# A two-layer decoder trunk on eight cores: token rows loaded from ScalarE's queue, squares of latent chunks added by GpSimd, and the first weight block in two pieces

**Profiler page.** The page is one execution under the profiler, slowest core; times in us unless marked ns, Lnnn a source line. Parts: engine busy times, 40 slices in busy tenths (PEclk is TensorE's granted clock), DMA queues, the critical chain, the costliest instruction groups (busy, mean ns, idle before and its releaser), DMA issues.

```text
span 620.9 us, 9109 instructions; the slowest of 8 cores (613.9 to 620.9 us)
## 1 busy us (share of the span) xinstructions
PE 591.8 (95%) x3436; PEld 461.4 (74%) x3436; DVE 338.5 (55%) x651; ACT 324.3 (52%) x641; POOL 164.4 (26%) x193
## 2 busy tenths in 40 slices
PE   5999899999999998999999998998989999999996
PEld 4788899999999876888888887998973333443631
DVE  3694645788698755645745645645540152654121
ACT  4565877787787736655645544746550212333100
POOL 0580000032112462740921912234341021110000
PEclk9999799999999999999999999999999999999999
DMA  8996788966666430103213024699999999999996
GB/s 216 319 288 194 230 240 262 295 203 207 206 200 207 137 106 1 69 0 94 77 32 105 35 67 138 198 307 325 306 302 321 338 316 305 332 333 315 329 336 210
DMA packets 37947, 131.94 MB, mean 212 GB/s; under 512 B 4240, under 2 KB 4496, under 8 KB 37904
## 3 DMA queue, kind: packets, MB, share of 16 engines
q1 hardware_dynamic: 37904, 131.37, 67.5%
HBM read 130.83 MB, written 0.52 MB: 212 GB/s over the span
## 4 chain that ended last, share of the span: by engine, by line
PE 71%; DMA 12%; ACT 7%; DVE 6%; issue 2%; POOL 1%; SPq 0%; DVEq 0%; ACTq 0%
PE bank L1736 16%; PE bank L2116 10%; PE bank L1740 8%; PE bank L1757 6%; PE bank L1759 6%; PE bank L1758 6%; PE bank L2101 4%; DMA raw_a<-in_wo 3%; DMA raw_c<-in_wob 3%; PE bank L2105 2%; PE bank L2013 2%; DMA raw_a<-in_ckv 2%; DMA xk_raw<-in_xk 2%; ACT high_a L748 2%; DMA raw_a<-in_qup 1%
## 5 line engine op out<-in xcount | busy, mean ns | idle before, releaser
L1161 DVE TENSOR_TENSOR low_a<-raw_a,high_a 128x1024 fp32r<-128x1024 f32 (+1 forms) x110 | 130.6, 1201 | 75.4 <-ACT high_a L748 74.6
L748 ACT ACTIVATE high_a<-raw_a 128x1024 fp32r<-128x1024 f32 (+1 forms) x116 | 114.7, 1004 | 56.0 <-DMA raw_a<-in_wo 25.0
L1736 PE MATMUL bank<-xq,high_a 128*128 128x384 f32 x320 | 95.8, 366 | 0.0
L1740 PE MATMUL bank<-xq,low_a 128*128 128x192 f32 x320 | 78.2, 255 | 0.0
L1736 PE MATMUL bank<-qn,high_a 128*128 128x384 f32 x256 | 74.2, 361 | 3.7 <-POOL low_a L661 3.7
L1740 PE MATMUL bank<-qn,low_a 128*128 128x192 f32 x256 | 62.1, 252 | 1.0 <-DVE qn L1161 1.0
L1740 PEld LDWEIGHTS bank<-xq,low_a 128*128 128x128 f32 x320 | 61.8, 194 | 0.0
L1736 PEld LDWEIGHTS bank<-xq,high_a 128*128 128x128 f32 x320 | 60.9, 191 | 0.2 <-issue 0.2
L1757 PE MATMUL bank<-high_a,c_hi 128*128 128x512 f32 x128 | 50.7, 396 | 1.1 <-DVE kr_l L1161 1.1
L1736 PEld LDWEIGHTS bank<-qn,high_a 128*128 128x128 f32 x256 | 47.4, 188 | 4.1 <-issue 4.1
L1759 PE MATMUL bank<-high_a,c_lo 128*128 128x512 f32 x128 | 49.9, 390 | 0.0
(11 more groups left out here) (295 smaller groups left out, 1219.4 us busy)
## 6 DMA issues: line engine op xcount, KB each, us to landing
raw_a<-in_gate SPq DMA_DIRECT2D x32, 512.0 KB, 4.8
raw_a<-in_wo SPq DMA_DIRECT2D x32, 512.0 KB, 6.2
raw_c<-in_bin SPq DMA_DIRECT2D x31, 512.0 KB, 8.7
raw_b<-in_bin SPq DMA_DIRECT2D x30, 512.0 KB, 9.5
raw_c<-in_wob SPq DMA_DIRECT2D x22, 512.0 KB, 15.3
raw_a<-in_qup SPq DMA_DIRECT2D x12, 512.0 KB, 5.0
raw_b<-in_kvw SPq DMA_DIRECT2D x10, 512.0 KB, 8.2
raw_b<-in_wob SPq DMA_DIRECT2D x10, 512.0 KB, 17.8
```

The lines of the kernel that those rows point to most:

```text
L748: return nc.scalar.activation(dst, src, ACT.Copy)
L1161: return nc.vector.tensor_tensor(dst, src, high.bitcast(F32), ALU.subtract)
L1736: return nc.tensor.matmul(dst[:, 0:2 * WIN].rearrange("p (a w) -> p a w", a=2), w_hi[:, cols], both, start=first, stop=last)
L1740: return nc.tensor.matmul(dst[:, 0:WIN], w_lo[:, cols], highs, start=False, stop=False)
```

**Old kernel.**

| | us |
|---|---|
| median of three runs | 622.46 |
| lowest, highest | 619.77, 624.58 |
| the profiled execution, time | 622.72 |
| its span (core 7, the slowest; the others from 613.9) | 620.9 |
| TensorE busy in the span | 591.8 (95%) |
| VectorE, ScalarE, GpSimd busy | 338.5, 324.3, 164.4 |
| mean granted TensorE clock of core 7 | 0.995 |

**Reference program.**

```python
def rms_norm(x, g):
    xf = x.astype(jnp.float32)
    y = xf * lax.rsqrt(jnp.mean(xf * xf, axis=-1, keepdims=True) + EPS)
    return (y * g.astype(jnp.float32)).astype(x.dtype)

def mla_mixer(h, cos, sin, w_in, g_qa, w_q_up, g_kva, w_kv_up, g_qn, g_kn, w_o):
    B, S, _ = h.shape
    proj = h @ w_in
    c_q, c_kv, k_rope, gate = jnp.split(
        proj, [MLA_Q_LORA, MLA_Q_LORA + MLA_KV_LORA, MLA_Q_LORA + MLA_KV_LORA + MLA_ROPE], axis=-1)
    q = (rms_norm(c_q, g_qa) @ w_q_up).reshape(B, S, MLA_HEADS, MLA_QK)
    kv = (rms_norm(c_kv, g_kva) @ w_kv_up).reshape(B, S, MLA_HEADS, MLA_NOPE + MLA_V)
    ...
    o = dense_causal_attention(q, k, v).reshape(B, S, MLA_WIDTH)
    return (o * jax.nn.silu(gate)) @ w_o
...
# x (1, 512, 2048) f32; a_w_in (2048, 3136); both latents are 512 wide
x = x + mla_mixer(rms_norm(x, a_norm[i]), ...)
```

**Change tried.** Four things change. The token rows are issued by ScalarE on its own DMA queue, two at a time, and the squares are taken in another order (none in the query-latent stage, but two after the latents; the last two at gate 5). GpSimd adds the four squared chunks of a latent, so that TensorE sums one tile where it summed four, for the key latents once, after query chunk 1. The first `ckv` block comes in two pieces, its first 128 columns ahead of the first input part; the three products of that chunk come first. The gains come by ScalarE's queue, and the first two latent copies come ahead of the split of the fourth `cq` block.

```diff
-SQUARES_AFTER = {13: 2, 17: 2, 21: 2, 26: 1, 27: 1, 31: 1, 32: 1, 35: 1, 37: 1}
-SQUARED_AT_KEY = {15: 2}
-SQUARED_AT_CQ = {1: 6}
-SQUARED_AT_GATE = {0: 8, 2: 10, 4: 12}
+SQUARED_AT_KEY = {14: 2}
+SQUARED_AT_CQ = {}
+SQUARED_AT_GATE = {0: 6, 2: 8, 4: 10, 5: 12}
@@ SyncE
-                sp.dma_start(raw(r, width), io[name][i]).then_inc(ld[plan.slot[r]], 16)
                 if r == 0:
-                    sp.dma_start(gains[:, :], io["gains"]).then_inc(s_gains, 16)
-                if r in XK_AFTER:
+                    sp.dma_start(raw(0, width)[:, 0:P], io[name][i][:, 0:P]).then_inc(ld_b[PIECE], 16)
+                    sp.dma_start(xk_raw[:, 0:1, :], io["xk"][0][:, 0:S]).then_inc(ld_b[0], 16)
+                    sp.dma_start(raw(0, width)[:, P:width], io[name][i][:, P:width]).then_inc(ld[0], 16)
+                else:
+                    sp.dma_start(raw(r, width), io[name][i]).then_inc(ld[plan.slot[r]], 16)
...
-                for _ in range(SQUARES_AFTER.get(r, 0)):
-                    load_squares()
@@ GpSimd
+            def added(squares, signal):
+
+                for c in range(1, KL):
+                    pool.wait_ge(signal, c + 1)
+                    ins = nc.gpsimd.tensor_tensor(squares[:, 0, :], squares[:, 0, :], squares[:, c, :], ALU.add)
+                    if c < KL - 1:
+                        link(ins)
+                ins.then_inc(signal, 1)
+
+            added(sq_c, s_sqc)
             factors(F_X, P, 2)
+            added(cq_sq, s_cqsq)
@@ ScalarE
+            nc.scalar.dma_start(gains[:, :], io["gains"]).then_inc(s_gains, 16)
...
+            def load_squares(first):
+
+                if first:
+                    act.wait_ge(s_xsq, first)
+                for q in range(first, first + SQ_RING):
+                    name, i = SQUARES[q]
+                    nc.scalar.dma_start(sq_raw[q % SQ_RING][:, :], io[name][i]
+                                        ).then_inc(ld_b[XK_UNITS + XQ_UNITS + q % SQ_RING], 16)
...
+                    squared[0] += SQ_RING
+                    if squared[0] < len(SQUARES):
+                        load_squares(squared[0])
...
-            splits(1)
+            act.wait_ge(ld_b[PIECE], 16)
+            copy(high(0)[:, 0:P], raw(0, P))
...
+            key_input_high(0)
             for k in range(KD):
                 splits(k + 1)
...
+                    load_squares(0)
...
             splits(unit("cq", 3))
-            input_squares(4)
-            splits(unit("cq", KL))
...
-            for j in range(KL):
-                latents_high(j)
+            latents_high(0)
+            latents_high(1)
+            splits(unit("cq", KL))
+            latents_high(2)
+            latents_high(3)
             rotary_halves()
+            input_squares(4)
@@ VectorE
+            dve.wait_ge(s_xh, 1)
+            rest(low(0)[:, 0:P], raw(0, P), high(0)[:, 0:P])
+            key_input_low(0)
...
-            input_mean()
             for j in range(KL):
                 latents_low(j)
...
                 if j == 1:
                     latent_mean()
+                    input_mean()
@@ TensorE
-            def token_sums(dst, squares):
-
-                for t in range(2):
-                    for c, v in enumerate(squares):
-                        mm = nc.tensor.matmul(dst[:, t:t + 1], v[:, t * OWN:t * OWN + P], ones[:, 0:1],
-                                              start=c == 0, stop=c == len(squares) - 1)
+            def token_sums(dst, squares, step, tiles):
+
+                for t in range(tiles):
+                    mm = nc.tensor.matmul(dst[:, t:t + 1], squares[:, t * step:t * step + P], ones[:, 0:1],
+                                          start=True, stop=True)
                 mm.then_inc(s_sum, 1)
...
+                pe.wait_ge(s_xh, 1)
+                nc.tensor.matmul(latent_bank(0)[:, :], high(0)[:, 0:P], xk_hi[:, 0, :], start=True, stop=False)
+                pe.wait_ge(s_xl, 1)
+                nc.tensor.matmul(latent_bank(0)[:, :], low(0)[:, 0:P], xk_hi[:, 0, :], start=False, stop=False)
+                nc.tensor.matmul(latent_bank(0)[:, :], high(0)[:, 0:P], xk_lo[:, 0, :], start=False, stop=False)
+                chunks = [(latent_bank(j), slice(j * P, (j + 1) * P)) for j in range(1, KL)]
                 pe.wait_ge(s_hi, 1)
...
-                if j < 2:
-                    latent_sums(2 * j)
-                    latent_sums(2 * j + 1)
+                if j == 1:
+                    pe.wait_ge(s_sqc, KL + 1)
+                    token_sums(sums_bank, sq_c[:, 0, :], P, TT)
...
-                    pe.wait_ge(s_cqsq, KL)
+                    pe.wait_ge(s_cqsq, KL + 1)
                     pe.wait_ge(s_tab, TAB_PARTS)
-                    token_sums(bank[3], [cq_sq[:, c, :] for c in range(KL)])
+                    token_sums(bank[3], cq_sq[:, 0, :], OWN, 2)
```

More of the change, by code:

```diff
@@ L90 @@
 SQ_RING = 2
+PIECE = XK_UNITS + XQ_UNITS + SQ_RING
 SQUARES = [("xw", i) for i in range(4)] + [("xs", i) for i in range(2 * TT)]
-SQUARES_AFTER = {13: 2, 17: 2, 21: 2, 26: 1, 27: 1, 31: 1, 32: 1, 35: 1, 37: 1}
-SQUARED_AT_KEY = {15: 2}
-SQUARED_AT_CQ = {1: 6}
-SQUARED_AT_GATE = {0: 8, 2: 10, 4: 12}
+SQUARED_AT_KEY = {14: 2}
+SQUARED_AT_CQ = {}
+SQUARED_AT_GATE = {0: 6, 2: 8, 4: 10, 5: 12}
 XK_AFTER = {0: 0, 1: 1, 2: 2, 4: 3, 5: 4, 6: 5, 8: 6, 10: 7, 12: 8}
@@ L529, in load_plain @@
                 sp.dma_start(plain(unit_of(v)), io[name][i]).then_inc(ld_b[v % RING], 16)
[L531 to L541, removed]
             for r, (name, i) in enumerate(plan.src):
@@ L547, in _ @@
                 width = CKV_W if name == "ckv" else UW
-                sp.dma_start(raw(r, width), io[name][i]).then_inc(ld[plan.slot[r]], 16)
                 if r == 0:
-                    sp.dma_start(gains[:, :], io["gains"]).then_inc(s_gains, 16)
-                if r in XK_AFTER:
+                    sp.dma_start(raw(0, width)[:, 0:P], io[name][i][:, 0:P]).then_inc(ld_b[PIECE], 16)
[3 more added lines that the diff above has]
+                    sp.dma_start(raw(r, width), io[name][i]).then_inc(ld[plan.slot[r]], 16)
+                if r and r in XK_AFTER:
                     n = XK_AFTER[r]
@@ L762, in split @@
                 width = CKV_W if name == "ckv" else UW
-                copy(high(r)[:, 0:width], raw(r, width)).then_inc(s_hi, 1)
+                first = 0 if r else P
+                copy(high(r)[:, first:width], raw(r, width)[:, first:width]).then_inc(s_hi, 1)
             def splits(end):
@@ L770, in _ @@
             squared = [0]
+            def load_squares(first):
[5 more added lines that the diff above has]
+                                        ).then_inc(ld_b[XK_UNITS + XQ_UNITS + q % SQ_RING], 16)
             def input_squares(end):
                 while squared[0] < end:
[L775 to L782, removed]
+                    for q in range(squared[0], squared[0] + SQ_RING):
+                        act.wait_ge(ld_b[XK_UNITS + XQ_UNITS + q % SQ_RING], 16 * (q // SQ_RING + 1))
+                        name, i = SQUARES[q]
+                        sums = ss_w if name == "xw" else ss_k
+                        v = sq_raw[q % SQ_RING][:, :]
+                        nc.scalar.activation(v, v, ACT.Square,
+                                             accum_out=sums[:, i // 2, i % 2:i % 2 + 1]).then_inc(s_xsq, 1)
+                    squared[0] += SQ_RING
+                    if squared[0] < len(SQUARES):
+                        load_squares(squared[0])
             def out_ready(n):
@@ L808, in query_input_high @@
                 ins.then_inc(s_xh, 1)
+            key_input_high(0)
             for k in range(KD):
                 splits(k + 1)
-                if k in XK_PARTS:
+                if k and k in XK_PARTS:
                     key_input_high(XK_PARTS.index(k))
@@ L1180, in split @@
                 if name == "ckv":
-                    rest(low(r)[:, 0:LORA], raw(r, LORA), high(r)[:, 0:LORA])
+                    first = 0 if r else P
+                    rest(low(r)[:, first:LORA], raw(r, LORA)[:, first:LORA], high(r)[:, first:LORA])
                     rest(high(r)[:, CKV_W:CKV_W + ROPE], raw(r, CKV_W)[:, LORA:CKV_W],
@@ L1232, in query_mean @@
             def query_mean():
-                dve.wait_ge(s_sum, KL + 1)
+                dve.wait_ge(s_sum, 2)
                 nc.vector.scalar_tensor_tensor(out=q_eps[:, :], in0=bank[3][:, 0:2], scalar=1.0 / LORA,
@@ L1256, in latent_mean @@
             def latent_mean():
-                dve.wait_ge(s_sum, KL)
+                dve.wait_ge(s_sum, 1)
                 nc.vector.tensor_scalar(lat_mean[:, :], sums_bank[:, 0:TT], 1.0 / LORA, None,
@@ L1790, in halves @@
                 return lambda k: (v[:, k, :].rearrange("p (a w) -> p a w", a=2), v[:, k, 0:WIN])
[L1792 to L1798, removed]
-            def first_row():
+            def first_row():
+                pe.wait_ge(s_xh, 1)
[4 more added lines that the diff above has]
```

(9 more changed lines are left out.)

**Estimate beforehand.** TensorE was taken as the bound where the change acts. Gains of 6.0 and 1.3 us, less 3.5 if the clock falls, gave 3.8 us with the fall or 7.3 without; predicted 617.5 us, range 612.5 to 621.5.

**Outcome.** Slower: a run takes 0.89% more time than it did.

The changed kernel took 628.58 us (median of 8 runs, 625.85 to 630.51), the kernel before 623.3 us in 8 runs beside it (619.77 to 625.98): a ratio of 1.0089, 95% interval 1.0056 to 1.0122. It is slower by 5.3 us. The forecast was 617.5 us, with a range that ended at 621.5.

A forecast was written before the change was run, and what follows sets the result against it.

The forecast's parts named there:

- may take a little: Gate stage: ScalarE's DMA issues there were said to take a little of the gain; no size given.
- a way to a slower kernel: Gate stage: ScalarE's loads and late squares delay query joins a microsecond each, clock stays low, 629 us; over 1% slower 0.04.
- The new bank wait: Query latents: TensorE waits about 2.4 us for the first query chunk's bank; clock falls again, about two chances in three.
- the third chunk's start: Query latents: third query chunk starts at 73.4 us instead of 79.4, 6.0 us gained.
- the sums as 0.9 and 0.5 us: Query latents: four one-column matmuls instead of sixteen leave about 0.9 us; query sums go from 1.84 to about 0.5.
- The forecast gain of 3.8 us with the fall: Query latents: 6.0 us gained, 1.3 later, 3.5 lost again if the clock falls; 7.3 us without the fall.
- The wait for the squares: Query latents: TensorE's 2.36 us wait for ScalarE's latent squares, followed by half clock that cost about 3.5 us.
- nothing at the front: Front: first products start a little sooner, but row 2 is held by an input piece; no gain counted.
- later stages shift along: After the query latents: later stages follow TensorE and shift along with it; no size of their own.

**Why the prediction was wrong.**

**The main cause of the loss is one new wait, in the gate stage.** The change moved the last two token-row squares from gate 4 to gate 5, right behind gate 4's own two, whose end ScalarE must await before it can issue the last rows. ScalarE's `q_g` (a query times its gain, the next thing that TensorE needs from it) comes behind these squares. TensorE waited 8.4 us for it on the slowest core and 2.3 to 6.0 us on the others (median 4.6; at most 1.3 before), then worked at the 1.2 GHz level for some microseconds: from `q_g`'s product to the rotary sums it took 17.6 us (median) instead of 15.5. On the slowest core the stretch from the query latents' sums to the rotary keys' sums grew by 9.9 us: 8.2 for this wait, 2.0 for the half clock, 0.7 for a wait for a joined query, 0.3 of small differences, less 1.3 that the shorter sums gave. By medians of the cores the stretch grew from 49.6 to 57.6 us, on a kernel slower by 5.3 us; a second new wait, of 0.2 to 2.0 us for a split on the other seven cores, lies at gate 2, where ScalarE stood 0.2 to 1.5 us for a row block on the same cores. With the last pair alone moved to gate 6, on a chip of lower clock, the stretch went back from 56.2 to 50.7 us (49.7 in the kernel before there), and the median span of cores 4 to 7 from 640.3 to 634.0 us (633.1 before), with no overlap of the executions.

**The wait has two parts, and on most cores the smaller is the one that is easier to see.** On the slowest core ScalarE issued the rows at 117.7 us and stood at their squares from 124.3; they landed at 126.2 and 130.1, so that 4.7 of the 8.4 us are landing waits. On the other cores these were 0.3 to 2.4 us, and the larger part, 2.0 to 3.6 us, was ScalarE's own work ahead of `q_g`: the two squares (2.1 us), a split and a copy. When the changed kernel was measured again, one core had no landing wait and TensorE still waited 3.56 us. With the pair left at gate 5 and its rows issued two gates earlier, the wait for `q_g` had a median of 1.1 us, but there the squares of gate 4 were gone from this place too. No run changes the landing or the work alone.

**The step that failed** is the one that put ScalarE's work in the gate stage at almost nothing: its issues "may take a little". It counted the cost of issuing (0.9 us for two; 0.82 measured) and neither the two squares that now stand ahead of `q_g` nor the landing of their rows. In its place the runs showed the wait of 8.4 us (2.3 to 6.0 on the other cores) and 2 us of half clock behind it. The numbers for the landing stood in the trace of the kernel before: its row loads took 6.9 us (median) and up to 11.0 us to land, and its last pair was issued at 107.2 and 110.6 us for squares at 118.6. The change left 6.5 us. The forecast had a way to a slower kernel, at 629 us, with a chance of 0.04 for over 1% slower, near the measured 628.6; but it had a microsecond lost at each query join, not one wait of eight. That the number agrees is luck.

**Right in its mechanism: the query latents, on the core they were read from.** The new bank wait was forecast as 2.4 us and took 2.42, the third chunk's start as 73.4 us and was 72.8 (79.3 before), the sums as 0.9 and 0.5 us and took 0.95 and 0.50, and the clock fell to half after the wait. The forecast gain of 3.8 us with the fall counts the 1.3 us of the query latents' shorter sums. To the start of these sums it is 2.5 us, and 3.5 were measured (94.12 to 90.63); to their end it is 3.8, and 4.8 were measured (95.82 to 90.99).

**Mis-sized: that gain on the others.** The median of the cores gained only 2.3 us to the start of these sums. The wait for the squares, 2.36 us on the core that was read, was 0.4 to 2.8 us on the others, and on one of them (behind a wait of 1.12 us) the clock hadn't fallen at all before the change, though it had on another behind 0.43 us; after the change it fell on all eight. The forecast took the slowest core's row for all.

**Right: nothing at the front.** Row 2 of the first weights (counted from 0) started 0.45 us sooner on the slowest core, and the query chunks at the same median, 60.5 us.

**Right, but on one chip hidden in the time of the slowest core: that later stages shift along.** In the first measurement they did: from the rotary sums to the end both kernels took 472 us within 0.7. On the chip where both kernels were measured again, cores 4 to 7 came to the rotary sums 7.8 us later with the changed kernel and were done 7.2 us later. Cores 0 to 3 there, at a granted clock of about 0.94, came to these sums 5.4 us later and were done only 1.7 us later, so that the time of the slowest core was 648.3 us against 646.9, inside the scatter. The Trainium skill, page "TensorE: Matmul & The Clock Gate", section "Seeing it yourself", tells of a peak-current limit that holds a whole die at 13/16 of the clock while three or more cores run dense matmuls. The granted 0.81 to 0.82 of most cores from 20 to 40 us, with TensorE busy throughout, agrees on these chips; the first measurement, at 1.00 in such windows on all eight cores, doesn't.

**Open.** What the wait is worth on a chip that holds its clock was not measured by taking it away there: all runs without it came to chips of the low clock. How it divides into landing and work is read from traces, not from a run that takes one away. Why cores 0 to 3 lose less than cores 4 to 7 on the chip of the repeated measurement isn't shown.

**What to carry to other kernels.**

Before an operation moves in an in-order engine's program, take two distances from the trace: from the load's issue (and from what the issue itself must wait for) to the use, and the longest landing of such loads in that stretch. Then add up the engine's own work between its last slack and what the bottleneck engine awaits from it: two pairs of squares at neighbouring gates are 4.2 us of work ahead of one small copy, landed or not. With a ring of two buffers, "one step later for the squares" is also "one step later for the next load"; here the pair had to move by one gate more (median wait for `q_g` 1.4 us). Read a wait that a change is to remove on all cores, and ask whether it still exists when the bottleneck engine runs slower. When the cores of one die run at a lower clock, compare the other die's cores too: the slowest core alone hid a gain of 6.3 us. And if an engine is behind, moving its work shifts the wait to the next thing it owes (here from a bank to the tables' copies) unless work leaves the stretch.

**What the runs showed of the hardware.**

- A 512 KB load issued by ScalarE at 117.7 us took 8.5 us to land and the one right behind it 12.0 us, while in windows of 2 us from 118 to 128 us the DMA engines moved 234 to 307 GB/s for weights and rows together, and 139 in the next. (The Trainium skill, page "DMA: Bandwidth & Descriptors", section "Anatomy of one DMA — SWDGE (gpsimd) path", gives about 2.0 us plus bytes over 436 GB/s for a DMA on GpSimd's path. An estimate by that formula is 3.2 us, for another path than ScalarE's queue; the measured landings are 2.7 and 3.7 times that.)
- A pair of DMA issues in ScalarE's program took 0.82 us of its sequencer, and the split behind it started after 0.89 us of idle time, each of five times on the slowest core, 4.5 us in all. On another core one such pair took 3.05 us.
- Measurements of one kernel differ more than these kernels do. The kernel before took 623 us in the first measurement and 641 and 647 us on the two chips of the later ones, with granted clocks in TensorE's busy stretch from 20 to 40 us of 1.00 in the first and 0.81 to 0.82 in the trace on the chip of 647 us.
- On that chip the two dies differed: in the kernel before, cores 0 to 3 had a mean granted clock of 0.94 and a median span of 641.7 us, cores 4 to 7 had 0.96 and 633.1 us.
- GpSimd's add of 128x512 float32 took 1.3 to 1.5 us here, where its multiply of the same shape took 1.05 us in the kernel before (GpSimd's durations in a trace are rough).
